# Four changes to a two-layer decoder kernel: where two input tiles are loaded, which engine gates, and how the final tile's sums are split

## What was changed

1. `x_in(1)` no longer waits for weight block 3 and goes right behind chunk 15; SP then waits for block 6 instead of block 7 before chunk 16. Pool waits for tile 1 of x before it loads blocks 4 to 7.
2. `XSTG` is 36 instead of 48. Tile 3 of x is loaded by Pool, before its gate product of step 13, once 36 chunks are summed.
3. In a `z` task, step 1 is one DVE operation, z plus bias, clipped from below at -60; step 2 is ACT's exp(-z) from that copy; step 5, the product, is DVE's. Pool has no part in it, and the negated bias is no longer made.
4. For the final tile, the sums 0 to 3 over the first seven pairs are made one in each of the last four units with a turn of their own, those of sums 4 and 5 after the loop; the eighth matmul of the six follows once the last gating product is there. Sums 6 and 7 use banks 7 and 6, and the squares are summed in bank 0 after all.

```diff
-NSTG, XSTG = 6, 48
+NSTG, XSTG = 6, 36
-ZMAX = 2.0 ** 60
+ZMIN = -60.0
...
             w.wait_ge(s_m[buf_of(15)], 16 * nth_of[15])
-            for j in range(3, 8):
+            load(wA_d, 3, WCH(3), s_w[3])
+            w.wait_ge(s_x[1], 16)
+            for j in range(4, 8):
                 load(wA_d, j, WCH(j), s_w[j])
             for j in range(8):
                 e.dma_start(out=WO(j), in_=wAo_d[j]).then_inc(s_wo[j], 16)
 
             for k in range(32):
+                if k == 13:
+                    w.wait_ge(s_red, XSTG)
+                    e.dma_start(out=xT[:, :, tl(3)], in_=xT_d[:, :, tl(3)]).then_inc(s_x[3], 16)
...
-                    elif t.kind == "z" and i == 2:
-                        w.wait_ge(s_ez, t.at["ez"])
-                        e.tensor_scalar(out=ez, in0=ez, scalar1=ZMAX, scalar2=None, op0=ALU.min).then_inc(s_zc, 1)
-                    elif t.kind == "z" and i == 5:
-                        ...
-                        e.tensor_tensor(out=gate(t.jh, t.tt), in0=zb, in1=ez, op=ALU.mult).then_inc(s_zg, 1)
...
                 if i == 16:
-                    w.wait_ge(s_w[3], 32)
                     x_in(1)
-                    w.wait_ge(s_w[7], 32)
+                    w.wait_ge(s_w[6], 32)
                 elif i == 21:
                     x_in(2)
-                elif i == XSTG:
-                    w.wait_ge(s_red, XSTG)
-                    x_in(3)
...
+                elif n - 4 <= s < n:
+                    jo = s - (n - 4)
+                    w.wait_ge(s_E, n)
+                    if jo == 0:
+                        w.wait_ge(s_oz, 31)
+                        w.wait_ge(s_wob, 128)
+                    out_b(ps[:, jo, :], 3, jo, range(7))
+            w.wait_ge(s_P, n)
+            for jo in (4, 5):
+                out_b(ps[:, jo, :], 3, jo, range(7))
             w.wait_ge(s_oz, 32)
-            w.wait_ge(s_E, n)
-            w.wait_ge(s_P, n)
-            for jo in range(8):
-                if jo >= 6:
-                    w.wait_ge(s_xb, 24 + jo - 5)
-                out_b(ps[:, jo % 6, :], 3, jo)
-                if jo >= 2:
-                    stats(11, [jo - 2], sqF)
-            stats(11, [6, 7], sqF)
+            for jo in range(6):
+                out_b(ps[:, jo, :], 3, jo, range(7, 8))
+            w.wait_ge(s_xb, 24)
+            w.wait_ge(s_ln, 11)
+            for jo, bankno in ((6, 7), (7, 6)):
+                out_b(ps[:, bankno, :], 3, jo, range(8))
+            w.wait_ge(s_xb, 25)
+            stats(11, range(8), sqF, 0)
...
-                    elif t.kind == "z" and i == 1:
-                        ...
-                        e.activation(out=ez, in_=bank(t), func=AF.Exp, scale=-1.0, bias=nbz[:, buf, :]).then_inc(s_ez, 1)
-                        e.activation(out=zb, in_=bank(t), func=AF.Identity, bias=bias3[:, buf, 3:4], scale=1.0).then_inc(s_zb, 1)
+                    elif t.kind == "z" and i == 2:
+                        w.wait_ge(s_zb, t.at["zb"])
+                        e.activation(out=ez, in_=zb, func=AF.Exp, scale=-1.0).then_inc(s_ez, 1)
...
+                    elif t.kind == "z" and i == 1:
+                        w.wait_ge(s_pj, t.at["pj"])
+                        w.wait_ge(s_b3, 2 * t.jh + 1)
+                        if t.at["zb"] > 1:
+                            w.wait_ge(s_zg, t.at["zb"] - 1)
+                        e.tensor_scalar(out=zb, in0=bank(t), scalar1=bias3[:, buf, 3:4], scalar2=ZMIN, op0=ALU.add, op1=ALU.max).then_inc(s_zb, 1)
+                    elif t.kind == "z" and i == 5:
+                        w.wait_ge(s_zb, t.at["zb"])
+                        w.wait_ge(s_zs, t.at["zs"])
+                        e.tensor_tensor(out=gate(t.jh, t.tt), in0=zb, in1=ez, op=ALU.mult).then_inc(s_zg, 1)
```

More of the change, by code:

```diff
@@ L175, in front_part @@
         after = self.task[("prep", 1, 0)] = Task("prep", 1, nsteps=10)
-        after.bankno, after.bank_free = 6, ("b3", 3)
+        after.bankno, after.bank_free = 6, ("b3", 2)
         for i in range(2):
@@ L547, in tensor, with stats @@
             w = Waits(e)
-            def stats(no, cs, src):
+            def stats(no, cs, src, bankno=7):
                 for c in cs:
@@ L553, in stats @@
                         w.wait_ge(s_ln, no)
-                    e.matmul(ps[:, 7, :], lhsT=ONES, rhs=src[:, c % src.shape[1], :], start=(c == 0), stop=(c == 7)).then_inc(s_st, 1)
+                    e.matmul(ps[:, bankno, :], lhsT=ONES, rhs=src[:, c % src.shape[1], :], start=(c == 0), stop=(c == 7)).then_inc(s_st, 1)
             def out_a(tt, jo):
@@ L562, in out_a @@
                 elif tt == 3 and jo == 0:
-                    w.wait_ge(s_b3, 6)
+                    w.wait_ge(s_b3, 4)
                 if 8 * tt + jo > 0:
@@ L568, in out_a, with out_b @@
                 i.then_inc(s_oA, 1)
-            def out_b(dst, tt, jo):
-                for j in range(8):
+            def out_b(dst, tt, jo, js):
+                for j in js:
                     i = e.matmul(dst, lhsT=WOB(j)[:, jo * 128:(jo + 1) * 128], rhs=gate(j, tt), start=(j == 0), stop=(j == 7))
-                i.then_inc(s_out, 1)
+                if js[-1] == 7:
+                    i.then_inc(s_out, 1)
             def prep_a(j):
@@ L634, in part @@
                         w.wait_ge(s_oz, t.chain)
-                        out_b(bank(t), t.tt, t.jo)
+                        out_b(bank(t), t.tt, t.jo, range(8))
                     elif t.kind == "fin" and i == 0:
@@ L766, in rsqrt @@
                     w.wait_ge(s_nP, 8 * (no - 5))
-                e.activation(out=r, in_=BG, func=AF.Ln, scale=1.0 / D, bias=EPS).then_inc(s_ln, 1)
+                e.activation(out=r, in_=src, func=AF.Ln, scale=1.0 / D, bias=EPS).then_inc(s_ln, 1)
                 w.wait_ge(s_ln, no + 1)
@@ L880, in scalar @@
             w.wait_ge(s_fx, 16)
-            rsqrt(11, rstdF[:, 1, :])
+            rsqrt(11, rstdF[:, 1, :], ps[:, 0, :])
         def vector(e):
@@ L944, in part @@
                         e.tensor_copy(out=bias3[:, buf, :], in_=bank(t)[:, 0:4]).then_inc(s_b3, 1)
-                        w.wait_ge(s_b3, 3 * t.jh + 1)
-                        e.tensor_scalar(out=nbz[:, buf, :], in0=bias3[:, buf, 3:4], scalar1=-1.0, scalar2=None, op0=ALU.mult).then_inc(s_b3, 1)
                         e.tensor_copy(out=vbias[:, buf, :], in_=bank(t)[:, 128:256]).then_inc(s_b3, 1)
```

22 lines of the change are left out of this document (8 added, 14 removed), and 4 rows, old and new, of the table COUNTS.

## What the kernel has to compute

```python
def short_conv_layer(x, c, ...):
    shift, scale, gate = modulation(c, mod_w, mod_b, 3)        # silu(c) @ w + b
    h = rmsnorm(x, norm_g) * (1 + scale) + shift
    b_gate, c_gate, u, z = split(h @ w_in, 4)
    y = b_gate * causal_dwconv(c_gate * u, conv_w) * silu(z)   # 3 taps
    return x + gate * (y @ w_out)

def stick_breaking_layer(x, c, k, v, ...):
    q, z = split(h_b @ w_qz, 2)                                # h_b: modulated norm of x
    o = stick_breaking_attention(q, k, v)                      # 16 heads of 64, causal
    return x + gate * ((o * silu(z)) @ w_out)

# k, v = split(h_kv @ w_kv, 2), h_kv: another modulated norm of the same x
out = rmsnorm(stick_breaking_layer(short_conv_layer(x)), final_norm_g)
```

## Where the time went without the edit

| | |
|---|---|
| median of 3 runs | 1190.35 us (1189.0 to 1191.56) |
| the profiled execution's own time | 1191.48 us |
| its span on core 1, the slowest | 1189.9 us (cores from 1179.5) |
| PE busy | 980.5 us (82%) |
| DVE busy | 879.2 us (74%) |
| ACT busy | 816.1 us (69%) |
| POOL busy | 211.6 us (18%) |
| SP's and Pool's queues, share of 16 engines | 14.3% and 10.3% |

### Its profile

The page is one execution under the profiler, slowest core; times in us unless marked ns, Lnnn a source line. Parts: engine busy times, 40 slices in busy tenths (PEclk is TensorE's granted clock), DMA queues, the critical chain, the costliest instruction groups (busy, mean ns, idle before and its releaser), DMA issues.

```text
span 1189.9 us, 19339 instructions; the slowest of 8 cores (1179.5 to 1189.9 us)
## 1 busy us (share of the span) xinstructions
PE 980.5 (82%) x6112; PEld 410.5 (34%) x6112; DVE 879.2 (74%) x1443; ACT 816.1 (69%) x999; POOL 211.6 (18%) x171
## 2 busy tenths in 40 slices
PE   0482989968999897887998998989989999887866
PEld 0141434423444443332433333433334334332212
DVE  0641398847844732899899898998988988878883
ACT  0230533412555443999999999999999999976872
POOL 0040121101135312210121212121221131200000
PEclk9987899988999997998999999999999999999997
DMA  8989747345203002002001002010020020101103
GB/s 206 230 161 174 203 115 210 101 127 174 89 14 58 1 1 46 8 2 36 2 1 36 2 1 37 2 33 5 1 36 2 1 36 2 18 1 72 72 29 112
DMA packets 28978, 73.13 MB, mean 61 GB/s; under 512 B 2128, under 2 KB 2128, under 8 KB 28880
## 3 DMA queue, kind: packets, MB, share of 16 engines
q1 hardware_dynamic: 21968, 50.92, 14.3%
q0 software_dynamic: 6912, 20.97, 10.3%
HBM read 84.47 MB, written 8.39 MB: 78 GB/s over the span
## 4 chain that ended last, share of the span: by engine, by line
PE 44%; ACT 16%; issue 14%; DVE 13%; DMA 10%; SPq 1%; POOL 1%; DVEq 0%; ACTq 0%; POOLq 0%
PE ps L620 9%; PE ps L658 8%; ACT scratch_sb L872 5%; PE ps L567 4%; PE ps L572 4%; PE ps L694 4%; DMA xT_sb<-xT 4%; PE ps L629 4%; DMA xT_sb<-modT 4%; ACT scratch_sb L862 3%; ACT scratch_sb L857 3%; PE ps L708 3%; PE ps L724 3%; DMA xn_sb<-modT 2%; PE ps L730 2%
## 5 line engine op out<-in xcount | busy, mean ns | idle before, releaser
L872 ACT ACTIVATE scratch_sb<-ps 128x2048 bf16<-128x2048 f32 (+1 forms) x160 | 279.3, 1746 | 29.6 <-PE ps L730 15.0
L620 PE MATMUL ps<-xn_sb,wch_sb 128*128 128x512 bf16 x768 | 186.2, 386 | 10.9 <-DVE xn_sb L925 4.8
L1085 DVE TENSOR_TENSOR scratch_sb<-scratch_sb 128x2048 bf16<-128x2048 bf16 (+1 forms) x160 | 177.6, 1110 | 3.7 <-ACT scratch_sb L857 3.7
L658 PE MATMUL ps<-xn_sb,scratch_sb 128*128 128x512 bf16 x768 | 178.1, 383 | 0.0
L862 ACT ACTIVATE scratch_sb<-scratch_sb 128x1024 bf16<-128x1024 bf16 (+1 forms) x160 | 163.7, 1023 | 0.0
L857 ACT ACTIVATE scratch_sb<-ps 128x1024 bf16<-128x1024 f32 (+1 forms) x160 | 157.2, 983 | 7.7 <-PE ps L694 7.7
L1069 DVE TENSOR_SCALAR scratch_sb<-scratch_sb 128x2048 bf16<-128x2048 bf16 (+1 forms) x160 | 103.2, 645 | 70.6 <-ACT scratch_sb L872 70.5
L483 POOL TENSOR_SCALAR scratch_sb<-scratch_sb 128x512 f32<-128x512 f32 x32 | 68.3, 2135 | 369.1 <-ACT scratch_sb L828 369.1
L1073 DVE TENSOR_TENSOR scratch_sb<-scratch_sb 128x1024 bf16<-128x1024 bf16 (+1 forms) x160 | 124.6, 779 | 0.1
L694 PE MATMUL ps<-scratch_sb,cst_sb 128*128 128x512 bf16 (+1 forms) x320 | 90.0, 363 | 32.9 <-ACT scratch_sb L862 31.9
L620 PEld LDWEIGHTS ps<-xn_sb,wch_sb 128*128 128x128 bf16 x768 | 69.4, 99 | 114.5 <-issue 46.8
(11 more groups left out here) (92 smaller groups left out, 1291.3 us busy)
## 6 DMA issues: line engine op xcount, KB each, us to landing
xT_sb<-modT SPq DMA_DIRECT2D x32, 512.0 KB, 7.4
xn_sb<-modT SPq DMA_DIRECT2D x32, 512.0 KB, 4.3
xT_sb<-xT SPq DMA_DIRECT2D x4, 2048.0 KB, 25.4
wch_sb<-wB POOLq DMA_DIRECT2D x16, 512.0 KB, 7.1
scratch_sb<-wA POOLq DMA_DIRECT2D x12, 512.0 KB, 19.1
outT<-xT_sb SPq DMA_DIRECT2D x3, 2048.0 KB, 7.3
wch_sb<-wA POOLq DMA_DIRECT2D x4, 512.0 KB, 12.6
outT<-xT_sb SPq DMA_DIRECT2D x4, 512.0 KB, 3.0
```

The lines of the kernel that those rows point to most:

```text
L620: m = e.matmul(bank(t), lhsT=wch[:, buf, kc, g * 128:(g + 1) * 128], rhs=xn[:, t.tt, kc, :], start=(kc == 0), stop=(kc == 7))
L658: i = e.matmul(ps[:, (4 * k + gi) % 6, :], lhsT=WCH(j)[:, kc, g * 128:(g + 1) * 128], rhs=xn[:, tt, kc, :], start=(kc == 0), stop=(kc == 7))
L872: e.activation(out=Xb[:, u % NX, :, :, c0:TT].rearrange("p a b c -> p (a b) c"), in_=ps[:, 0:4, c0:TT], func=AF.Exp, scale=0.125).then_inc ...
L1085: e.tensor_tensor(out=Xs, in0=Xs, in1=Pb[:, s % 2, None, :, c0s:TT].to_broadcast([128, 2, 2, TT - c0s]), op=ALU.mult).then_inc(s_A, 1)
```

## A guess before measuring

Four places were taken to bound the kernel: waits for x and for a modulation chunk, ScalarE in the attention loop, and the tail. Terms of 10 + 10 + 1 + 9 + 10 = 40 us gave 1150 us, range 1136 to 1168.

## On the chip

Run time went down by 2.4%.

The changed kernel takes 1162.22 us (median of 4 runs, 1161.3 its fastest) against 1189.94 us for the kernel before beside it. The ratio is 0.9759, with a 95% interval of 0.9742 to 0.9776: faster by 28 us, where 40 were forecast. The profiled execution took 1161.74 us (span 1160.2, core 0, now the slowest; before it was core 1). In some executions of any of these kernels the cores of one die show a lower granted clock and take longer (1203.4 us in one of the four here); the ratios leave such executions out.

What follows compares the result with a forecast made beforehand.

Steps and rivals of the forecast that it cites:

- rival B: Attention loop: TensorE or VectorE takes ScalarE's place, term 4 gives 0, the other terms as forecast: 1159 us; chance 0.13.
- term 4: Attention loop: ScalarE's shorter z work saves up to 16.0 us, of which 9 show.
- term 2: Fourth tile's x, issued by Pool before gate 13: the long wait for a modulation chunk shrinks, 10 us gained.
- Term 1: Second tile's x, issued behind chunk 15: it lands earlier and TensorE's wait for it goes, 10 us gained.
- Term 3: Start of attention: Pool's mask no longer late, 3 gained, less VectorE's in-order wait for z; net 1 us.
- Term 5: Tail: the final tile's sums are mostly made ahead of the last gating product, 10 us gained.
- A: Loads give nearly nothing: terms 1 and 2 together give 3 us instead of 20, time 1167; chance 0.15.
- D: Attention loop: VectorE becomes the bound by waiting in order and the kernel gets slower, 1203 at 2 us a z; chance 0.03.

Runs made afterwards that it cites:

- e4: Changed kernel with Pool's gates of steps 0 and 1 ahead of its wait for the second tile, output weights two at a time before gates 3 to 6: 1153.7 us.
- e3: Changed kernel with the fourth tile's x as before, on SyncE's queue ahead of chunk 48: ratio 0.9753 to the kernel before.
- e8: Changed kernel with the fourth tile's x loaded in four 512 KB pieces, one before each of gates 13 to 16: ratio 0.9679 to the kernel before.
- e2: Changed kernel with z read twice by ScalarE and clipped and multiplied on Pool, as before: ratio 0.9708 to the kernel before.
- e9: Changed kernel with a further, discarded ScalarE exponential per z in step 1, which VectorE's z waits for: ratio 0.9797 to the kernel before.
- e7: Changed kernel with ScalarE's exp(-z) made twice in step 2, the second waiting for the first: ratio 0.9893 to the kernel before.
- e10: Changed kernel with ScalarE's exp(-z) moved from step 2 to step 1, read from the bank, its clip left out: 1159.9 us.
- e12: Changed kernel with the edits of e4, e8 and e10 together: 1141.6 us, ratio 0.9585 to the kernel before.
- e11: Changed kernel with both load edits, e4 and e8, together: 1147.75 us, ratio 0.9628 to the kernel before.
- e5: Changed kernel with each z projection over four of eight feature blocks, half the matmuls: ratio 0.9609 to the kernel before.
- e6: Changed kernel with VectorE's gate product made twice, the second waiting for the first: ratio 0.9744 to the kernel before.
- e1: Changed kernel with the final tile's eight sums made as before, all behind the last unit: ratio 0.987 to the kernel before.

## Afterwards

### Why the prediction was right, and where it was not

The time, 1162, lies in the range (1136 to 1168) and 12 above the forecast; it is rival B's time (1159, term 4 at nothing) with half of term 2 gone as well.

**Term 1: 10, measured 11.9.** The times of the path came out: the landing (82; 81.4), Pool's issues in front of the first product (8.6 us; 8.4), the product (90.6; 90.27), TensorE's restart (93.2; 92.64). The tile was issued at 57.6 rather than 65.7, as soon as chunk 15 was issued and not when it had landed, and took 23.7 us rather than 16; the two errors cancelled, so that the landing was right by luck. The later restart of TensorE, 13.6 us, that the prediction took as the price of the move was no part of it: e4 shows 14.9 us more at step 4 by Pool's order alone. No run takes back this change by itself; its 11.9 us is read from the stretch.

**Term 2: 10, measured 5.5 (5.0 by e3).** The step that failed is "about 4.5 us wait and some for chunk 38, of which I count 3". I took a chunk's 4.5 us from a time with no other load, and said of the tile's own transfer only that it had time until step 19. Chunk 36 cost less than that, a wait of 0.7; chunk 38 cost 9.7, because it shared the engines with the tile and took 13.5 us. e3 against the changed kernel has the step's loss at 7.4 by the y of step 13, where 3 were counted, and e8, which spreads the same 2 MB over four gates, gets 4.2 back, so that the term would have been 9.7 with the tile in pieces. (The Trainium skill, DMA: Bandwidth & Descriptors, "Queues, rings and completion order", says that an engine takes turns between queues packet by packet; the trace agrees as far as it shows: 432 packets of one and 283 of the other passed in the same 13.5 us.) The worry that Pool's issue itself would take 4.4 us did not come true: it took 0.97. The last chunk's sum ended at 298.8 instead of 313.4, where "about 20 us earlier" was forecast. It is no support for the 303.4 of this term, which was reckoned without term 1: the profiled core was already 10.7 ahead at the y of step 12, so 4 of the 14.6 belong to this term.

**Term 3: 1, measured 2.3 ahead of unit 0.** The mask's wait of 3.08 us is gone, and TensorE's wait for the normalizations grew from 4.82 to 6.28: 1.5 against, as forecast. TensorE's timeline in the changed kernel:

```profile
434.24 5.72 PE L618 MATMUL ps<-xn_sb,wch_sb 128*128 128x512 bf16 x16 [6.28 <-DVE xn_sb L930]
```

**Term 4: 9, measured -0.1 over the loop (0.9 by e2).** The step that failed is "ScalarE's idle share is only 1.5 of 81, which says all". It was read as: ScalarE is full, so what is taken from it comes back, and a little over half of it was counted. The 2.1 us a period did leave ScalarE (79.6 to 77.5), and the period did not shrink. What the runs show in its place is that the price of ScalarE's time depends on where in the unit it stands. The edit removed 1.14 us from the first half of a unit, where ScalarE waits for TensorE's scores anyway and a further exponential costs at most 0.24 (e9), and added one to the second half, where it costs 0.70 (e7). By these prices the exchange is 0.57 to 0.70 added and 2 x 0.24 = 0.48 saved, 0.1 to 0.2 lost for each z, where the forecast had 9/28 = 0.3 gained. This tells why most of the 9 didn't come, but it doesn't close the sum: over 24 z it makes 2 to 5 us lost, and units 20 to 140 gained 1.9 (3.3 by e2). What gave the rest is open; the Pool stalls that went away (3.2 us a period on one line) are a candidate that no run takes by itself. The prices hold near the changed kernel and not as a law: e10, which takes the exponential out of the second half and puts it in the first, gave 0.1 a z in units 20 to 140 (0.19 in e12 against e11) and not 0.70 - 0.24 = 0.46. VectorE's wait ahead of z (19.1 us) suggests itself, but e9 has 17.3 of it and its price is in the 0.24 already, so why the second gain is smaller stays open. Against the kernel before, which has one more bank reading in the first half and Pool's product, e10 has 486.4 - 482.0 = 4.4, 0.18 for each z. Which engine sets the pace of the changed loop stays open: TensorE alone does not (e5, 0.24 of 0.86), and VectorE does not at the one place that e6 tried (0.07 of 0.68).

**Term 5: 10, measured 10.0 (10.5 by e1).** Right, with no cost in the loop.

**The rivals.** A's sum for the loads (3) was wrong: they gave 17 (11.9 - 0.6 + 5.5). D had the kernel slower, which it is not, and e6 finds no price for more of VectorE's work. B is what happened in size; its words, that one engine took ScalarE's place, no run bears out. The saved time went into ScalarE's own wait for TensorE's scores.

### What to carry to other kernels

In a loop where several engines pass work around a ring, ask for each removed instruction which wait of its own engine comes next behind it: here one more exponential ahead of a wait cost at most 0.24 us, and behind it 0.70, though both count alike in the busy share. The two prices were not additive, so measure the exchange itself. A load moved off a queue still shares the DMA engines with that queue, so price the transfers that are needed while it moves, and split it where they are urgent. And where an engine issues loads for later and also does work that others need now, the order of the two can be worth as much as the load's own place: here 14.9 us at step 4, of which 5.6 went again by step 12, against 11.9.
